# First norm's shift and scale from TensorE block by block, four feed-forward columns advancing together

**Trace summary.** One profiled execution on the slowest core, in us unless ns is written; L12 is line 12 of the kernel. 1 busy time (PEld: TensorE's weight loads), 2 busy tenths in 40 slices (PEclk: granted clock), 3 DMA queues, 4 the chain that ended last, 5 costly groups with the idle time before them and its releaser, 6 DMA issues.

```text
span 855.7 us, 14585 instructions
## 1 busy us (share of the span) xinstructions
PE 837.4 (98%) x5738; PEld 762.5 (89%) x5738; DVE 589.1 (69%) x1186; ACT 474.4 (55%) x787; POOL 436.8 (51%) x210
## 2 busy tenths in 40 slices
PE   7999999999899999999999999999999999999997
PEld 2388899999699999999999988999999888888886
DVE  4897979976667797676767869776547544454445
ACT  4542344442656665555555765555446766666665
POOL 4775512223663478888788400200000688888883
PEclk9999999999999999999999999999999999999999
DMA  9967566655377456556555445364535555565651
GB/s 342 377 229 244 170 245 197 217 187 162 138 227 229 153 173 197 192 175 189 182 179 191 163 148 186 89 210 133 176 119 172 173 173 183 187 197 185 196 187 72
DMA packets 45895, 161.36 MB, mean 189 GB/s; under 512 B 5234, under 2 KB 5506, under 8 KB 45700
## 3 DMA queue, kind: packets, MB, share of 16 engines
q1 hardware_dynamic: 45824, 160.43, 57.1%
q10 hardware_dynamic: 4, 0.01, 0.0%
HBM read 159.37 MB, written 1.05 MB: 187 GB/s over the span
## 4 chain that ended last, share of the span: by engine, by line
PE 87%; DVE 5%; DMA 3%; ACT 3%; issue 1%; POOL 0%; SPq 0%; DVEq 0%; ACTq 0%
PE bank L657 14%; PE bank L662 14%; PE bank L660 13%; PE bank L1036 9%; PE bank L1042 5%; PE bank L1125 2%; PE bank L1127 2%; PE bank L1129 2%; PE bank L1077 2%; PE bank L1075 2%; PE bank L1073 2%; DVE wlo L519 2%; PE bank L935 2%; DMA ada_sc<-in_ada 2%; PE bank L765 1%; PE bank L759 1%
## 5 line engine op out<-in xcount | busy, mean ns | idle before, releaser
L519 POOL TENSOR_TENSOR wlo<-raw,whi 128x1024 fp32r<-128x1024 f32 (+1 forms) x171 | 399.3, 2353 | 374.3 <-ACT whi L1307 374.2
L1307 ACT ACTIVATE whi<-raw 128x1024 fp32r<-128x1024 f32 (+1 forms) x253 | 258.2, 1026 | 62.5 <-PE bank L662 23.6
L1735 DVE SCALAR_TENSOR_TENSOR accs<-bank,vec,accs 128x189 f32<-128x189 f32 (+4 forms) x440 | 161.2, 434 | 71.2 <-ACT accs L1598 71.2
L657 PE MATMUL bank<-h,whi 128*128 128x256 f32 x504 | 143.7, 286 | 0.0
L662 PE MATMUL bank<-h,whi 128*128 128x256 f32 x504 | 142.3, 283 | 0.0
L660 PE MATMUL bank<-h,wlo 128*128 128x256 f32 x496 | 140.5, 283 | 0.7 <-DVE wlo L519 0.7
L519 DVE TENSOR_TENSOR wlo<-raw,whi 128x1024 fp32r<-128x1024 f32 x82 | 99.6, 1227 | 17.5 <-ACT whi L1307 16.9
L657 PEld LDWEIGHTS bank<-h,whi 128*128 128x128 f32 x504 | 96.7, 192 | 0.7 <-issue 0.3
L662 PEld LDWEIGHTS bank<-h,whi 128*128 128x128 f32 x504 | 96.7, 192 | 0.0
L660 PEld LDWEIGHTS bank<-h,wlo 128*128 128x128 f32 x496 | 95.2, 192 | 1.1 <-DVE wlo L519 1.0
L1036 PE MATMUL bank<-h,whi 128*128 128x512 f32 x352 | 88.4, 392 | 0.5 <-DVE gl L1732 0.4
(11 more groups left out here) (357 smaller groups left out, 1854.4 us busy)
## 6 DMA issues: line engine op xcount, KB each, us to landing
raw<-in_up SPq DMA_DIRECT2D x88, 512.0 KB, 3.5
raw<-in_w_in SPq DMA_DIRECT2D x45, 512.0 KB, 4.5
raw<-in_down SPq DMA_DIRECT2D x44, 512.0 KB, 3.5
ada_kT<-in_adaT SPq DMA_DIRECT2D x22, 512.0 KB, 4.1
raw<-in_w_out SPq DMA_DIRECT2D x16, 512.0 KB, 4.6
raw<-in_w_in_t SPq DMA_DIRECT2D x12, 512.0 KB, 4.6
ada_vM<-in_adaT SPq DMA_DIRECT2D x10, 512.0 KB, 4.7
ada_buf<-in_adaT SPq DMA_DIRECT2D x8, 512.0 KB, 12.2
```

What stands on the lines that cost most here:

```text
L519: return e.tensor_tensor(wlo[:, j % HL, 0:k], raw[:, j % RAW, 0:k], whi[:, j % HL, 0:k].bitcast(F32), ALU.subtract)
L657: e.matmul(ps, wh[:, k, :], xh(k), start=k == 0, stop=False)
L1307: e.activation(whi[:, j % HL, 0:(k1 - k0) * 128], raw[:, j % RAW, 0:(k1 - k0) * 128], ACT.Copy).then_inc(S.hi.up(j))
L1735: return e.scalar_tensor_tensor(out=out, in0=a, scalar=s, in1=b, op0=o1, op1=o2)
```

**Starting point.**

| | before |
|---|---|
| time, median of 3 runs | 855.45 us |
| the profiled execution's own time | 857.55 us |
| its span | 855.7 us |
| PE (TensorE) busy | 837.4 us, 98% |
| DVE (VectorE) busy | 589.1 us, 69% |
| ACT (ScalarE) busy | 474.4 us, 55% |
| POOL (GpSimd) busy | 436.8 us, 51% |
| chain that ended last, PE's share | 87% |
| first 10 us: DMA rate | 262 GB/s |
| 10 to 20 us, 20 to 30 us: DMA rate | 411, 410 GB/s |
| HBM read in all | 159.37 MB |
| granted TensorE clock, mean | 0.999 |

**Computes.**

```python
def modulate(h, shift, scale): return h * (1 + scale) + shift   # in substance
mx = (silu(c) @ ada_w + ada_b).reshape(b, 1, N_MOD, D_MODEL)
mc = (silu(c_ctx) @ ada_w + ada_b).reshape(N_MOD, D_MODEL)
hx = modulate(rmsnorm(x, norm1_g), mx[:, :, 0], mx[:, :, 1])
hc = modulate(rmsnorm(ctx, norm1_g), mc[0], mc[1])
ux = hx @ w_in
uc = hc @ w_in
...
```

**Change tried.** Shift and scale for both vectors now all come from TensorE, block by block of 128 features. `ada` is laid out so that one load of 1 MB holds, for one feature block `k`, 8 row blocks by 256 columns (128 of shift, 128 of scale). `cs` is widened with zeros to 32 columns, and the eight products of a block go to four column groups of the array, of 32 columns each, two products summed in each group. ScalarE copies the bank to `arow`; a product with `sel` adds the four groups and turns the result to partitions. VectorE no longer makes the shifts; it sums the squares in place of GpSimd. Loads of weights and of the modulation alternate in the queue. The four first feed-forward columns advance together over the blocks, and the products of block `k + 2`'s modulation stand between theirs. The low halves of the first four chunks are made by VectorE.

```diff
-            for k in range(KT):
-                if k == 3:
-                    means("x", M["sqs"][:, 0, :], 4, S.ssx, 7, (S.by_row, "x"))
-                if k == 4:
-                    w.wait_ge(S.ident, 0)
-                    spread("x", aux_bank("x"))
-                w.wait_ge(S.sc[k], 0)
-                for h in range(2):
-                    t = e.matmul(rows[h][0:2, :], M["cs"][:, k, :], M["ada_sc"][:, k, h * 512:h * 512 + 512],
-                                 start=k == 0, stop=k == KT - 1)
...
-            lins(columns, hc_all, 2)
-            for j in range(2, 8):
+            def mod_rows(k):
+
+                w.wait_ge(S.sc[k], 0)
+                if k:
+                    w.wait_ge(S.arow, k - 1)
+                for kb in range(KT):
+                    g = 32 * (kb % 4)
+                    t = e.matmul(mod_row(k)[g:g + 32, :], M["cs"][:, kb, :], M["ada_sc"][:, k, kb, :], start=kb < 4,
+                                 stop=kb >= 4, tile_position=(0, g))
+                t.then_inc(S.mod_rows.up(k))
+
+            def turn_rows(k):
...
+                for v in range(2):
+                    t = e.matmul(turned_at(k)[:, 2 * v:2 * v + 2], M["arow"][:, k % 2, v * 128:v * 128 + 128],
+                                 col("sel", 0, 2), start=True, stop=True)
+                t.then_inc(S.turned.up(k))
...
+            means("x", M["sqs"][:, 0, :], 4, S.ssx, 7, (S.by_row, "x"))
+            keep_busy(1)
             w.wait_ge(S.rowc, "cs")
+            mod_rows(0)
+            spread("x", aux_bank("x"))
+            turn_rows(0)
             keep_busy(1)
+            mod_rows(1)
+            step(0, (0, 1))
+            turn_rows(1)
+            step(0, (2,))
+            step(1, (0, 1))
+            mod_rows(2)
+            step(0, (3,))
+            turn_rows(2)
+            step(1, (2, 3))
+            mod_rows(3)
+            for k in range(2, KT - 2):
+                step(k, (0, 1))
+                turn_rows(k + 1)
+                if k + 2 < KT:
+                    mod_rows(k + 2)
+                step(k, (2, 3))
+            turn_rows(KT - 1)
+            for j in range(TOGETHER):
+                for k in (KT - 2, KT - 1):
+                    step(k, (j,))
+            for j in range(TOGETHER, 8):
...
# VectorE
-            for j in range(KT):
-                w.wait_ge(S.rowc, "cb")
-                ada_sum(j, 0, junk[:, :], row_of(0)).then_inc(own())
-                w.wait_ge(S.rows, "cbx")
-                w.wait_ge(own_dve, own_dve.n)
-                ada_sum(j, 1, None, row_of(1)).then_inc(S.ada.up(j))
...
+            los(1)
+            modulation(0)
+            w.wait_ge(S.by_row, "x")
+            tt(M["xr"][:, 0, :].rearrange("p (v t) -> p v t", v=2), M["xc"][:, :, 0, :],
+               M["rsx"][:, :].rearrange("p (v t) -> p v t", v=2), ALU.mult).then_inc(S.xr0.up(0))
+            scaled(0)
+            los(2)
+            operand_low(0)
+            modulation(1)
+            scaled(1)
+            los(3)
+            operand_low(1)
+            los(4)
+            for k in range(2, KT):
+                modulation(k)
+                scaled(k)
+                operand_low(k)
# SyncE
-            for j in range(8):
-                if j > 5:
-                    w.wait_ge(S.ada, j - 6)
-                ada(j)
-                scale(j)
-            loads(RAW)
+            loads(1)
+            modulation(0)
+            loads(2)
+            modulation(1)
+            loads(4)
+            for k in range(2, KT):
+                modulation(k)
+            loads(RAW + 2)
```

More of the change, by code:

```diff
@@ L54 @@
 FPAIRS = [(f, i) for f in range(2) for i in range(NFF)]
-ADA_OF = [[j] + ([j + 6] if j < 2 else []) for j in range(6)] + [list(range(16 + j, 48, 3)) for j in range(3)]
+ADA_OF = [list(range(16 + j, 48, 3)) for j in range(3)]
+TOGETHER = 4
 NVEC1 = VOFF["ffn_conv_b"]
@@ L158, in low_by @@
             out.append("pool")
+        elif j < TOGETHER:
+            out.append("dve")
         elif j <= ch("w_in", IN_Q + 3):
@@ L251, in program @@
         put("fgm", 11.09375, [128, 8])
-        put("cs", 11, [128, 8, 2])
+        put("ab1", 11, [128, 8])
         put("sqs", 94 + 16, [128, 8, 512])
-        put("crow", 94, [1, 2, 1024])
+        put("crow", 94, [1, 1024])
         put("xr", 94, [128, 8, 512])
@@ L276, in program @@
         put("maskf", Z + 100, [128, 1280])
[L277 to L280, removed]
+        put("ada_sc", Z + 44, [128, 8, 8, 256])
+        put("arow", Z + 108, [128, 2, 256])
+        put("cs", Z + 110, [128, 8, 32])
         put("hr", Z + 32, [128, 2, 512])
@@ L372, in program @@
             ctx = [landed(f"ctx{i}") for i in range(2)]
-            ada_in = [landed(f"ada{s}", ADA_OF[s]) for s in range(9)]
+            ada_in = [landed(f"ada{s}", ADA_OF[s]) for s in range(3)]
             w = [landed(f"w{s}", range(s, NCH, RAW)) for s in range(RAW)]
@@ L380, in program @@
             total = signal("total", ("x", "h0", "h1", "w_out", "mem", "down", "g0", "g1", "w_out2", "wo"))
-            rows = signal("rows", ("cb", "cbx", "rows", "turned"))
+            rows = signal("rows", ("cb",))
+            mod_rows = signal("mod_rows", range(KT))
+            turned = signal("turned", range(KT))
             tokens = signal("tokens", [("V", m) for m in range(3)] + ["fnet", "V2"])
@@ L394, in program @@
             hi = signal("hi", range(NCH))
-            rowc = signal("rowc", ("crow", "cs", "cb", "arow0"))
+            rowc = signal("rowc", ("crow", "cs", "cb"))
+            arow = signal("arow", range(KT))
             sqx = signal("sqx", range(8))
@@ L435, in program @@
             lb = signal("lb", ("less", "lb"))
-            ada = signal("ada", list(range(8)) + list(range(16, 48)))
+            ada = signal("ada", range(16, 48))
+            modk = signal("modk", range(KT))
+            xr0 = signal("xr0")
+            ab1 = signal("ab1")
+            ssx = signal("ssx", range(1, 8))
             both = signal("both")
             inv = signal("inv", NORMS)
-            mod = signal("mod", ("amul", "amul2"))
-            arow1 = signal("arow1")
+            mod = signal("mod", ("amul2",))
             scaled = signal("scaled", range(KT))
@@ L486, in program @@
             lo_pool = signal("lo_pool", [j for j in range(NCH) if LOW_BY[j] == "pool"])
-            ssx = signal("ssx", range(1, 8))
-            xr = signal("xr", range(KT))
+            xr = signal("xr", range(1, KT))
+            cs0 = signal("cs0")
             mask = signal("mask")
@@ L581, in ada_at, with mod_row, turned_at @@
         def ada_at(j):
[L583 to L586, removed]
+            s = (j - 16) % 3
+            return s, M["ada_kT"][:, s, :] if s < 2 else M["ada_vM"][:, :]
         def ht_bank(k):
[L589 to L594, removed]
+            return M["ht"][:, k % 2, :]
+        def mod_row(k):
+            return banks[5][:, 0:256]
+        def turned_at(k):
+            return banks[6 + k % 2][:, 0:4]
+        c_rows = psum[:, 2:4, :].rearrange("p a b -> p (a b)")
         sq_ring, ht_ring, sq_free, ht_free = Ring(2), Ring(2), {}, {}
-        ht_bank_free = {}
         def sq_user(key, signal, event):
@@ L803, in pe @@
             one_row = cst[0:1, 1:2].broadcast_to((1, 128))
-            rows = []
-            for h in range(2):
[L806 to L815, removed]
@@ L817, in pe @@
-            w.wait_ge(S.rowc, "cs")
+            w.wait_ge(S.const, "cst")
+            w.wait_ge(S.rowc, "crow")
+            for half in range(2):
+                t = e.matmul(banks[2 + half], one_row, M["crow"][:, half * 512:half * 512 + 512], start=True, stop=True)
+                lin_ring.until[2 + half] = (S.rowc, "cb")
+            t.then_inc(S.rows.up("cb"))
             def keep_busy(n):
                 for _ in range(n):
-                    e.matmul(banks[3], ident[:, :], M["rsx"][:, :], start=True, stop=True)
@@ L845, in pe @@
[L845 to L852, removed]
-            lins(columns, hc_all, 2)
-            for j in range(2, 8):
+                    e.matmul(banks[7], ident[:, :], M["sqs"][:, 7, :], start=True, stop=True)
@@ new lines, in pe, with step @@
+            columns = []
+            for j in range(TOGETHER):
+                slot, free = lin_ring.take(("ff", j), S.sgf, j)
+                columns.append((ch("w_in", IN_FF + j), banks[slot][:, :], free))
+            xh, xl, high, high_event, low, low_event = hc_all
+            def step(k, which):
+                first, last = k == 0, k == KT - 1
+                for c, ps, free in (columns[j] for j in which):
+                    if first:
+                        w.wait_ge(*free)
+                        w.wait_ge(S.hi, c)
+                    w.wait_ge(high, high_event(k))
+                    e.matmul(ps, weights(c)[0][:, k, :], xh(k), start=first, stop=False)
+                for c, ps, _ in (columns[j] for j in which):
+                    w.wait_ge(*lo(c))
```

(135 more changed lines are left out.)

21 lines of the change are left out of this document (4 added, 17 removed), and 2 rows, old and new, of the table VEC.

**Outcome.** New time over old: 1.0144, so slower.

The changed kernel takes 869.22 us (median of 4 runs, 869.09 to 870.39) against 856.81 us for the kernel before in the same comparison: ratio 1.0144, 95% interval 1.011 to 1.0179. It is 12.4 us slower. The forecast was 850.5 us. Executions of one kernel differ (the kernel before took 854.75 to 859.82 us over all its runs), so its median is 855.45 us above, 856.81 here, and 857.02 and 855.35 in the two later comparisons, to which the ratios of the experiments belong.

What follows compares the result with a forecast made beforehand. Modulation loads and following steps bound the kernel to 36.6 us, then TensorE. Terms -15.1 - 1.0 + 6.0 + 2.8 + 1.5 = -5.8 us, less 0.9 lost, leave -4.9: 850.5 us, range 844.5 to 859.

Steps and rivals of the forecast that it cites:

- the loads of the modulation and the steps behind them bound the head: Before the first feed-forward product: modulation streams in until 30.6 us, then rows of sums are closed, turned and applied until 36.60.
- the change would bring the first product forward: Head split by feature block: only one block must be in, so the first product starts by about 21.5 us, 15.1 us earlier.
- The squares: In the head: squares run without the copy between them, at 2.19 and 2.17 us, and are done near 12 us.
- four column groups of the array work at the same time: Modulation rows on TensorE: a block's sixteen passes cost 0.9 us if four groups run at once, 3.6 one after another.
- The six blocks of rows: New modulation rows on TensorE before the four columns are done: taken as 1.0 us per block, adding 6.0 us.
- the turnings: Between the first product and the end of the four columns: seven turnings at 0.4 us add 2.8 us.
- The strongest rival named: Column groups overlap little or not at all: six blocks cost 15.6 us more, ending near 866 us; slower overall given 0.14.
- early stalls on operands and weights 1.5: TensorE between the first product and the end of the four columns: early waits for operands and weights add 1.5 us.
- most is kept; 0.9 us is lost: VectorE takes over the sigmoids later in a burst, with 4.5 us of waiting there; 0.9 of the 5.8 us gain is lost.

**Why the prediction was wrong.**

Three points in time are used below: the first product of the columns, the start of the fifth column (when the four that advance together are done), and the first product on FN, a fixed point later in TensorE's order. `f` is what VectorE makes first from the sigmoid of a finished column, `qx` what it makes at the end of the chain of steps behind it, and TensorE cannot go on without `qx`.

The main cause: the 11.0 us that the first product came earlier were more than spent before the four columns were done, because VectorE makes TensorE's first operands and is slowed by GpSimd beside it; and then VectorE's chain behind column 0 was late. Where GpSimd's by-token scaling (seven instructions, 10.55 us from 21.6 us on) was moved to VectorE, the four columns were done 8.1 us earlier and the kernel took 863.33 us. Where VectorE's eight sums beside the columns were cut to an eighth, the stop of TensorE went and the kernel took 863.03 us. With both it took 856.81 us against 855.35 for the kernel before in that comparison (ratio 1.0009, 0.9996 to 1.0021); the changed kernel had taken 869.22 us, ratio 1.0144. So these two account, within what the runs resolve, for all of the loss. The cut sums show that the chain's length stops TensorE; that the chain came late because the four columns end together is shown by its start, and by a kernel in which only two columns advanced with the blocks: `f` began 2.8 us earlier, the stop was gone, and the product on FN came 2.7 us earlier, although the four columns ended 4.6 us later.

Point by point:

- That the loads of the modulation and the steps behind them bound the head, and that the change would bring the first product forward, was right in direction: 25.59 us instead of 36.60. The size was off: 21.5 us was forecast, 4.1 us too early. The squares ended at 12.5 us, as forecast within 0.5, but their sum only at 14.1, since its seven additions on VectorE follow at 0.80 us each. The product that keeps TensorE busy took 1.92 us ahead of the rows of block 0, and those rows 1.86 us, where the same sixteen passes took 1.00 later. VectorE's scaling of block 0 took 1.66 us and its shift 1.16 beside GpSimd (0.61 and 0.41 without it).
- That four column groups of the array work at the same time was right: sixteen passes of 256 columns took 1.00 us. The six blocks of rows took 6.4 us against 6.0, the turnings 3.2 against 2.8. The strongest rival named, columns that don't overlap, which would have ended near 866 us, did not come about; that the measured time lies near that figure is chance. The kernel became slower in a way that was not among those weighed.
- The step that failed is the term "early stalls on operands and weights 1.5". From the first product to the fifth column the changed kernel took 41.6 us: 21.8 of products (96 at 0.227), 6.4 of rows, 3.2 of turnings, and 10.2 of waiting and low clock, where 1.5 was forecast. The term had no row behind it: VectorE's steps between the blocks were not priced at all. With GpSimd beside it the low half of a weight took 2.29 us instead of 1.22, the low half of an operand 1.75 instead of 0.68, and TensorE, idle in between, fell to a granted clock of 0.61 over 25.6 to 38.6 us. With GpSimd's scaling moved to VectorE the stretch took 35.7 us, so 4.3 of the 10.2 would have stayed even then, still more than 1.5. Products put into the gaps held the clock at 1.00 and brought the stretch to 39.5 us (41.2 to 41.7 without them), but the whole kernel, 868.34 us, showed no clear gain: the clock was the smaller part. One part of the change made VectorE open to this: the shifted block lay in a PSUM bank before and lies in SBUF now, and before, the low half of an operand took 0.69 us although GpSimd was at work beside it. What that move alone cost was not tried.
- The second step that failed is "most is kept; 0.9 us is lost" for VectorE's burst. The 4.5 us of waiting that the profile of before shows were taken as slack, and the 0.9 had no row behind it. But what counts is when the chain begins: it takes 64.0 to 64.8 us from the first f to the first qx in every kernel with full sums, and it began at 63.97 instead of 48.96 us, since all four columns end together. TensorE stopped for 4.8 us and ran at a clock of 0.50 in the 3 us behind that. From the fifth column to the product on FN it took 162.2 us instead of 154.9, 7.3 us more. Of this 2.6 us came back between FN and the first product on ybh (13.0 us instead of 15.6), where the waits of 0.5 and 1.2 us for PP, copies that ScalarE makes, are absent in this execution. Over the eight kernels profiled this stretch took either 13.0 to 13.2 or 15.6 to 16.5 us, and the changed kernel and its near copy with products in the head's gaps are on different sides. So the 2.6 us are probably chance of the execution and no gain of the change; that was not tried.

The sum as measured, at the end of the four columns: 11.0 earlier start, 0.8 less for the products, then 6.4 and 3.2 for rows and turnings and 10.2 of stalls more, which makes 8.0 us later (67.19 - 59.17). With 7.3 more at the stop and 2.6 back it is 12.7 us, the difference of the spans.

Even without GpSimd beside it the early start bought nothing by the end of the columns: 59.07 us against 59.17. The first product then came at 23.34 us, 13.3 us earlier, and some 9 us of it went into rows and turnings, which stand between the products now, and some 4 into stalls. Before, the rows lay in time in which TensorE waited for the loads anyway.

**What to carry to other kernels.**

A term of a sum has to be priced with what its engine will have beside it: a VectorE duration from a stretch where GpSimd rests can be half of what it will be, or less, and where its inputs lie matters too. When several columns are advanced together, they also end together, and whatever consumes the first of them starts late (here its lead over the fifth column shrank from 10.2 to 3.2 us); follow the consumer's chain from its new start to the next place where TensorE needs it, instead of adding up its waits. Work moved from a stretch in which TensorE waits for loads into one in which it is the limit costs its full time, however well it is packed: here 9.6 us for rows and turnings.

**What the runs showed of the hardware.**

- GpSimd beside VectorE. A VectorE TENSOR_TENSOR of 128x1024 took 2.29 us against 1.22, one of 128x512 took 1.75 against 0.68, and a TENSOR_SCALAR of 128x256, with one tensor input, took 1.16 against 0.41. GpSimd's own instruction was at work in each case, and with GpSimd quiet all were short. With one input in a PSUM bank and the other in SBUF, the TENSOR_TENSOR of 128x512 took 0.69 us with GpSimd at work (kernel before). The Trainium skill, "SBUF — State Buffer", section "Summary: rules for kernel authors", says that of VectorE and GpSimd the second to issue blocks until the first has finished if VectorE is in a two-port mode, or has two inputs in SBUF while GpSimd's instruction reads SBUF. For the TENSOR_TENSORs the trace agrees: both inputs in SBUF, 1.07 us lost at each, within the length of one GpSimd instruction (10.55 us for seven), and none lost with an input in PSUM. For the TENSOR_SCALAR, with its one tensor input, only the case of the two-port mode is left in that rule; no run here shows which mode it ran in.
- Further on, with GpSimd's instructions of some 2.5 us beside them, single VectorE steps took 2.62 us against 0.55 (TENSOR_SCALAR of 128x512) and lost about 2.1 us each.
- Four column groups with float32 operands, two products summed in each group, ran 3.6 times as fast as one after another (0.0625 us for a pass of 256 columns against half of 0.45, an estimate by halving).
- Low clock behind a gap: after 4.8 us without a product the granted clock was 0.50 from 129 to 132 us and 0.73 from 132 to 135 us. With products in the gap it stayed at 1.00, worth 1.8 us from the fifth column to FN.
